# Four weight pieces in tile order at the end of the FFNs and of the gate stage, and tile 0 taken to its transposes before tile 1 at stage entries

## The chip, the core and the metric

One core of one Trainium2 chip runs the whole program. The metric is the device time of one launch in microseconds (us), the median over runs.

## What is computed

The reference runs two transformer blocks on 256 tokens of width 1024, all in float32. Cut to what the kernel's stages are:

```python
h = h + 0.5 * swiglu(rmsnorm(h, g0), w_gate, w_up, w_down)          # stage ffn0
h = h + concat(attention, gated_linear_attention)(rmsnorm(h) @ w_in) @ w_out   # mix0, its product "mix0o"
h = h + 0.5 * swiglu(rmsnorm(h, g2), ...)                           # ffn1
gate = sigmoid(rmsnorm(h, ple_gate_norm) @ ple_w_gate)              # ple
emb = rmsnorm(p @ ple_w_proj, ple_norm)                             # emb, a part of ple
h = h + gate * emb
x = h
x = x + rms_norm(ab_mixer(rms_norm(x)), g)                          # ab, its product "abo"
x = x + rms_norm(conv_ffn(rms_norm(x)), g)                          # ffn2
x = x + rms_norm(hgrn2_mixer(rms_norm(x)), g)                       # hg, its product "hgo"
x = x + rms_norm(conv_ffn(rms_norm(x)), g)                          # ffn3
```

`swiglu(x)` is `(silu(x @ w_gate) * (x @ w_up)) @ w_down`; `conv_ffn` puts a causal convolution over three tokens between the up product and the gate. The hidden width is 2816 in all four FFNs.

## The kernel before

**Precision.** Each float32 operand is split into a high part in a reduced format and a low part, the rest; each product is three matmuls (`three`, lines 292 to 294). ACT makes the high part of a weight piece with a copy (`split_hi`, line 272, output `whi`), VectorE the low part with a subtraction (`split_lo`, line 277, output `wlo`). A weight piece is 128 x 1024 numbers. SyncE loads two pieces at a time into `raw`. There are six places for pieces in `whi` and `wlo` (RING is 6), so `split_hi` of piece p waits until PE has counted piece p - 6 as used (semaphore `used`); `split_lo` waits for `hi_done`, PE for `lo_done`. All three counters go up in piece order, so the order of the pieces on ACT and VectorE is fixed.

**Tiles.** The 256 tokens are two tiles of 128 rows, t = 0 and 1. A product of width 1024 fills four PSUM banks, (t, b) in the order (0,0), (0,1), (1,0), (1,1), b being the half of the columns. One piece of such a product costs three matmuls of 512 columns per bank.

**A FFN** works in 11 groups of 256 hidden columns: four pieces for gate and up (`pe_gate_up`), then ACT and VectorE form the hidden values of the group (`act_hidden`, `dve_hidden`) and split them into `hidh` and `hidl` (lines 690 and 694, semaphore `hid_lo`), then two pieces for down (`pe_down`), which add to the four banks. The down product of a group runs one group late. The tail is written out: gate and up of groups 9 and 10, then down of groups 8 and 9, each piece over all four banks, and at last the two pieces of group 10 in tile order by `pe_last_pieces`: for each bank both pieces, so that tile 0's banks are complete before tile 1's. b stands for the tail's first piece in the code: down of group 8 are pieces b + 8 and b + 9, of group 9 b + 10 and b + 11, of group 10 b + 12 and b + 13. In ffn1 four transposes of the input p (`pe_turn_p`) stand before the last two.

**ple** computes `emb` (two pieces into banks 4 to 7) and the gate product (eight pieces into banks 0 to 3; the last two in tile order). The products abo, hgo and mix0o end with four pieces in tile order already.

**Stage entries.** Between two stages each engine runs its "between" function. On VectorE: `add(t)` adds the product to h (lines 448, 452 or 455), `gained(t, b)` multiplies h by the norm's gain (line 464). On ACT: `squares` sums the squares of h (line 354), `scale` multiplies by 1/rms (line 381), `act_turn` copies transposed values out of PSUM into `xh` (line 310); `dve_turn` makes `xl` of them (line 315). GpSimd turns the sum into 1/rms with three small operations (lines 413, 417, 420), in this order: those of the product's own norm for both tiles, then those of the next stage's norm. PE transposes a tile in eight instructions (line 300, 128 x 128) once it is scaled. In mix0, ple and ab (`TILE_FIRST`) PE then runs the next stage's first three pieces for tile 0 alone, transposes tile 1, runs the fourth piece for tile 0, and all four for tile 1. The other stages start once both tiles are turned. After abo, ffn2, hgo and ffn3 (`POST`) the product is normed before it is added: ACT sums its squares out of PSUM (`product_squares`), VectorE multiplies it by a gain (line 428).

F0, F1, ... are the next stage's first pieces, in the text below. Before, F0 to F3 are split in the tail of ffn0 and ffn1 and of ple, F0 to F2 in that of ffn2; for the other entries `LATE` puts F2 and F3 behind the entry. The order of work is written out by hand for each engine; each engine runs its own instructions strictly in this order.

The lines of ACT's entry that the steps touch:

```python
            for t, b in BANKS[:3]:
                product_squares(t, b)
            ...
            product_squares(1, 1)
            squares(0)
            scale(0, 0)
            scale(0, 1)
            squares(1)
            act_turn(act, X, 0, 0, 0)
            act_turn(act, X, 0, 1, 1)
            more_pieces(split_hi, act, X)
```

Of the kernel before, what the change touches and what calls it, by code (L numbers as in the profile page):

```python
# [89 lines left out]
def build(nc, A, out, numbered, stop=None):  # L90
# [3 lines left out]
    with ctx:  # L94
# [262 lines left out]
        def act_between(act, prev, X):  # L357
            def product_squares(t, b):
                if prev in POST:
                    act.wait_ge(*product_ready(prev, t, b))  # L360
                    act_squares(act, bank(2 * t + b), row_sums(prev)[0], t, b, f"{prev}.ps{t}{b}")
            for t, b in BANKS[:3]:
                product_squares(t, b)
            if prev == "ple":
                for t, b in BANKS:
                    act.wait_ge(*product_ready(prev, t, b))
                    nc.scalar.activation(cut(sgm, t, b), bank(2 * t + b), ACT.Sigmoid).then_inc(*steps.did("act", f"ple.g{t}{b}"))
# [5 lines left out]
            def squares(t):  # L373
                for b in range(2):
# [48 lines left out]
        def dve_between(dve, prev, X):  # L423
# [72 lines left out]

        def pe_between(pe, X, piece=None):


            for b in range(2):  # L500
                pe_turn(pe, X, 0, b, b, nrm, f"{X}.n0{b}")
# [28 lines left out]
        def pe_last_pieces(pe, X, p, parts, start=False):  # L530
# [83 lines left out]
        def pe_ffn(pe, n):  # L614
# [81 lines left out]
        def act_ffn(act, n, following):  # L696
# [31 lines left out]
            first_pieces(split_hi, act, following, (2,) if n == 2 else (2, 3))  # L728

        def dve_ffn(dve, n, following):  # L730
# [31 lines left out]
            first_pieces(split_lo, dve, following, (2,) if n == 2 else (2, 3))  # L762
# [1865 lines left out]
```

## Time and profile before

| what | value |
|---|---|
| runs | 1392.57, 1388.4, 1392.1 us; median 1392.1 |
| span of the profiled execution, first to last instruction | 1384.8 us |
| PE busy with matmuls | 1276.7 us, 92% of the span |
| VectorE, ACT, GpSimd busy | 64%, 49%, 14% |
| mean granted clock of TensorE | 0.960 |
| HBM | 207.6 MB read, 151 GB/s |

Of the profiled execution its span is given; the median of the runs is 7.3 us more, which is the start and the end around the span. PE works in nearly every slice of the span; the other engines prepare its operands. In a timeline row the number in square brackets is how long the engine was idle before that row, and behind the arrow stands what ended the wait. A row with x2 or more merges instructions that follow on one another. The granted clock is 1.00 at 2.4 GHz and 0.50 at 1.2 GHz.

### The profile page before, as it was taken

The numbers are of one execution on the slowest core, as the hardware profiler recorded it, in microseconds if no ns is written. First come the engines' busy times: TensorE is split into PE (matmuls) and PEld (weight loads), VectorE is DVE, ScalarE is ACT, GpSimd is POOL, SyncE is SP. The second block draws the span as 40 slices with busy tenths as digits, with TensorE's granted clock in tenths as the row PEclk, the third lists the DMA queues.
The fourth block names the chain that finished last, engine by engine and source line by source line (L and its number), as shares of the span: only waits on it lengthen the run. The fifth ranks groups of instructions, "written<-read, shape, count | busy, mean of one in ns | idle before, by whom it ended". The sixth has DMA issues, their size and how long they took to land.

```text
span 1384.8 us, 21385 instructions
## 1 busy us (share of the span) xinstructions
PE 1276.7 (92%) x8515; PEld 1175.0 (85%) x8515; DVE 886.7 (64%) x1127; ACT 674.7 (49%) x915; POOL 189.3 (14%) x181
## 2 busy tenths in 40 slices
PE   5999998878899999899989799999797879799998
PEld 5999997777899998689988699999696767799997
DVE  4554454697545545646666666667679897576666
ACT  5444444462544444645622545555696353555554
POOL 4000000331100000101425200000106261100000
PEclk9999999997999999979999899999898999899999
DMA  9855554212565554533312355555443134355540
GB/s 313 275 190 190 184 158 162 92 61 64 169 203 188 182 182 154 182 121 95 136 62 92 117 179 179 196 193 181 151 147 133 62 92 137 107 177 188 190 144 31
DMA packets 139419, 209.72 MB, mean 151 GB/s; under 512 B 9925, under 2 KB 101315, under 8 KB 139345
## 3 DMA queue, kind: packets, MB, share of 16 engines
q1 hardware_dynamic: 136080, 198.86, 43.3%
q0 software_dynamic: 2976, 9.23, 2.0%
q8 instruction: 52, 0.85, 0.2%
q10 hardware_dynamic: 288, 0.59, 0.1%
q14 instruction: 23, 0.18, 0.0%
HBM read 207.61 MB, written 1.05 MB: 151 GB/s over the span
## 4 chain that ended last, share of the span: by engine, by line
PE 77%; DVE 12%; ACT 5%; issue 3%; POOL 2%; DMA 1%; DVEq 0%; POOLq 0%; ACTq 0%
PE psum L292 23%; PE psum L293 23%; PE psum L294 23%; DVE arena L1142 1%; DVE arena L1154 1%; PE psum L300 1%; DVE arena L2232 1%; DVE arena L1152 1%; ACT arena L354 1%; PE psum L1838 1%; PE psum L1845 1%; DVE xl L315 1%; PE psum L1849 1%; ACT arena L381 1%; POOL small L420 1%
## 5 line engine op out<-in xcount | busy, mean ns | idle before, releaser
L292 PE MATMUL psum<-xh,whi 128*128 128x256 f32 x1696 | 485.3, 286 | 6.2 <-DVE wlo L277 3.0
L293 PE MATMUL psum<-xl,whi 128*128 128x256 f32 x1696 | 483.7, 285 | 0.0
L294 PE MATMUL psum<-xh,wlo 128*128 128x256 f32 x1696 | 483.5, 285 | 0.0
L277 DVE TENSOR_TENSOR wlo<-raw,whi 128x1024 fp32r<-128x1024 f32 x344 | 403.1, 1210 | 113.1 <-ACT whi L272 112.7
L272 ACT ACTIVATE whi<-raw 128x1024 fp32r<-128x1024 f32 x380 | 380.4, 1043 | 123.3 <-PE psum L294 123.2
L292 PEld LDWEIGHTS psum<-xh,whi 128*128 128x128 f32 x1696 | 329.6, 194 | 9.7 <-issue 6.3
L293 PEld LDWEIGHTS psum<-xl,whi 128*128 128x128 f32 x1696 | 329.5, 194 | 1.5
L294 PEld LDWEIGHTS psum<-xh,wlo 128*128 128x128 f32 x1696 | 329.3, 194 | 0.0
L292 PE MATMUL psum<-whi,xh 128*128 128x512 f32 (+2 forms) x336 | 134.1, 399 | 14.3 <-DVE xl L315 7.8
L292 PE MATMUL psum<-whi,hidh 128*128 128x512 f32 x360 | 140.6, 391 | 0.0
L293 PE MATMUL psum<-wlo,hidh 128*128 128x512 f32 x360 | 140.5, 390 | 0.0
L294 PE MATMUL psum<-whi,hidl 128*128 128x512 f32 x360 | 140.1, 389 | 0.0
L293 PE MATMUL psum<-wlo,xh 128*128 128x512 f32 (+2 forms) x336 | 129.9, 386 | 0.0
L294 PE MATMUL psum<-whi,xl 128*128 128x512 f32 (+2 forms) x336 | 129.7, 386 | 0.0
L678 DVE SCALAR_TENSOR_TENSOR arena<-psum,taps,arena 128x255 f32<-128x255 f32 (+1 forms) x176 | 72.7, 476 | 86.2 <-ACT arena L654 84.1
L413 POOL TENSOR_SCALAR small<-small 128x1 f32<-128x1 f32 x24 | 5.9, 246 | 820.8 <-ACT arena L354 820.5
L284 POOL TENSOR_TENSOR wlo<-raw,whi 128x1024 fp32r<-128x1024 f32 x36 | 93.6, 2601 | 112.6 <-DVE wlo L277 73.9
L292 PEld LDWEIGHTS psum<-whi,xh 128*128 128x128 f32 x336 | 67.3, 200 | 29.6 <-DVE xl L315 10.2
L654 ACT ACTIVATE arena<-psum,taps 128x256 f32<-128x256 f32 x88 | 42.6, 565 | 85.2 <-PE psum L294 85.2
L294 PEld LDWEIGHTS psum<-whi,hidl 128*128 128x128 f32 x360 | 67.6, 188 | 14.3
L292 PEld LDWEIGHTS psum<-whi,hidh 128*128 128x128 f32 x360 | 67.7, 188 | 13.1
L293 PEld LDWEIGHTS psum<-wlo,hidh 128*128 128x128 f32 x360 | 67.7, 188 | 12.7
(330 smaller groups left out, 1322.4 us busy)
## 6 DMA issues: line engine op xcount, KB each, us to landing
raw<-in_ffn_w_up SPq DMA_DIRECT2D x132, 512.0 KB, 5.0
raw<-in_ffn_w_down SPq DMA_DIRECT2D x88, 512.0 KB, 4.3
raw<-in_ffn_w_gate SPq DMA_DIRECT2D x44, 512.0 KB, 4.1
raw<-in_c_w_in SPq DMA_DIRECT2D x32, 512.0 KB, 4.5
raw<-in_ab_w_in SPq DMA_DIRECT2D x28, 512.0 KB, 4.8
raw<-in_w_in SPq DMA_DIRECT2D x18, 512.0 KB, 3.9
raw<-in_w_out SPq DMA_DIRECT2D x8, 512.0 KB, 5.2
raw<-in_ple_w_gate SPq DMA_DIRECT2D x8, 512.0 KB, 4.0
```

The source lines that it names most:

```text
L272: nc.scalar.activation(hi, r, ACT.Copy).then_inc(hi_done, 1)
L277: nc.vector.tensor_tensor(lo, r, hi.bitcast(F32), ALU.subtract).then_inc(lo_done, 1)
L284: nc.gpsimd.tensor_tensor(lo, r, hi.bitcast(F32), ALU.subtract).then_inc(lo_done, 1)
L292: nc.tensor.matmul(pe_out, sh, mh, start=start, stop=False, skip_group_check=True)
L293: nc.tensor.matmul(pe_out, sh, ml, start=False, stop=False, skip_group_check=True)
L294: return nc.tensor.matmul(pe_out, sl, mh, start=False, stop=stop, skip_group_check=True)
L300: last = nc.tensor.transpose(bank(to, c * P, P), tile[:, t, b * BANK + c * P:b * BANK + c * P + P], ident)
L315: nc.vector.tensor_tensor(lo, src, hi.bitcast(F32), ALU.subtract).then_inc(*steps.did("dve", f"{X}.xl{t}{b}"))
L354: nc.scalar.activation(cut(nrm, t, b), src, ACT.Square, accum_out=total[:, 2 * t + b:2 * t + b + 1])\
L381: nc.scalar.activation(cut(nrm, t, b), cut(nrm, t, b), ACT.Identity, scale=r[:, t:t + 1])\
L654: last = nc.scalar.activation(cg[:, q, j, c, :], psum[:, 4 + 2 * q + c, 256 * j:256 * j + 256], ACT.Identity, scale=tap(n, 2, f), bias=tap ...
L678: last = nc.vector.scalar_tensor_tensor(y, psum[:, 4 + 2 * q + c, 256 * j:256 * j + SEQ - lag], tap(n, k, g * 2 + (FC * j + c)), y, ALU.mu ...
```

## The change

1. FFN tails: after the down pieces of group 8, the four pieces of groups 9 and 10 run in tile order, bank by bank. PE now waits for group 10's hidden values (`ready`) within the first bank.
2. ple ends with four pieces in tile order (`first = 4` everywhere). The transposed p goes into `xh[:, 4:6]` and `xl[:, 4:6]` rather than into `hidh[:, 1]`, and in ple ACT waits for the end of `emb` before it writes the second half of tile 0 into `xh`. PE transposes tile 0 between emb's two pieces.
3. Into mix0, ple and ab: F2 and F3 are no longer split in the tail. ACT splits F2 after tile 0's scaling and F3 after tile 0 is turned; of tile 1's squares the first half stands ahead of tile 0's turns, the second behind. VectorE splits F2 before it adds tile 1, and F3 after tile 0's `xl`.
4. `squares(0)` stands ahead of `product_squares(1, 1)`, and VectorE's `gained(0, ...)` ahead of `prepare(1)`. Sigmoid of ple's gate is computed for tile 0 and tile 1 apart (`gate(t)`).
5. F2 of hg is split behind the entry (LATE of ffn2 is now (2, 3)).

```diff
@@ act_between
-            if prev == "ple":
-                for t, b in BANKS:
-                    act.wait_ge(*product_ready(prev, t, b))
-                    nc.scalar.activation(cut(sgm, t, b), bank(2 * t + b), ACT.Sigmoid).then_inc(*steps.did("act", f"ple.g{t}{b}"))
+            gate(0)
...
-            product_squares(1, 1)
             squares(0)
+            if prev in POST:
+                product_squares(1, 1)
             scale(0, 0)
             scale(0, 1)
-            squares(1)
-            act_turn(act, X, 0, 0, 0)
-            act_turn(act, X, 0, 1, 1)
+            if X in TILE_FIRST:
+                first_pieces(split_hi, act, X, (2,))
+                gate(1)
+                squares(1, (0,))
+                act_turn(act, X, 0, 0, 0)
+                if X == "ple":
+                    act.wait_ge(used, 2 * first_slot["ple"])
+                act_turn(act, X, 0, 1, 1)
+                squares(1, (1,))
+                first_pieces(split_hi, act, X, (3,))
+            else:
+                squares(1)
+                act_turn(act, X, 0, 0, 0)
+                act_turn(act, X, 0, 1, 1)
@@ dve_between
-            if prev in POST or prev == "ple":
-                prepare(1)
             gained(0, 0)
             gained(0, 1)
+            if X in TILE_FIRST:
+                first_pieces(split_lo, dve, X, (2,))
+            prepare(1)
             add(1)
             if X in TILE_FIRST:
                 dve_turn(dve, X, 0, 0, 0)
                 dve_turn(dve, X, 0, 1, 1)
+                first_pieces(split_lo, dve, X, (3,))
@@ pe_last_pieces
                     if (t, b) == (0, 0):
+                        if n in ready:
+                            pe.wait_ge(*ready[n])
                         pe.wait_ge(lo_done, p + n + 1)
@@ pe_out_last
-            first = 6 if part == "ple" else 4
+            first = 4
@@ pe_ffn
-            for m in range(2):
-                pe_down(pe, n, GROUPS - 3 + m, m, b + 8 + 2 * m, 0)
+            pe_down(pe, n, GROUPS - 3, 0, b + 8, 0)
+            pe.wait_ge(hid_lo, n * GROUPS + GROUPS - 1)
             if n == 1:
                 pe_turn_p(pe)
-            pe.wait_ge(hid_lo, n * GROUPS + GROUPS)
-            pe_last_pieces(pe, X, b + 12, [(hidh[:, 0, c, :], hidl[:, 0, c, :]) for c in range(2)])
+            pe_last_pieces(pe, X, b + 10, [(hidh[:, q, c, :], hidl[:, q, c, :]) for q in (1, 0) for c in range(2)],
+                           ready={2: (hid_lo, n * GROUPS + GROUPS)})
@@ act_ffn, dve_ffn the same with split_lo
-            first_pieces(split_hi, act, following, (2,) if n == 2 else (2, 3))
@@ act_turn_p
-            act.wait_ge(used, 2 * (first_slot["emb"] - 1))
-            nc.scalar.activation(hidh[:, 1], bank(6).rearrange("p (c t) -> p c t", c=2), ACT.Copy).then_inc(*steps.did("act", "emb.xh"))
+            act.wait_ge(used, tail_at(2 * first_slot["ffn1"]) + 8)
+            nc.scalar.activation(xh[:, 4:6, :], bank(6).rearrange("p (c t) -> p c t", c=2), ACT.Copy).then_inc(*steps.did("act", "emb.xh"))
@@ pe_ple
                 last.then_inc(used, 1)
+                if c == 0:
+                    pe_turn_first(pe, "ple")
@@ act_ple, dve_ple the same with split_lo
-            first_pieces(split_hi, act, "ab", (0, 1, 2, 3))
+            first_pieces(split_hi, act, "ab", (0, 1))
@@
-        LATE = {"x": (0, 1, 2, 3), "mix0o": (2, 3), "abo": (2, 3), "ffn2": (3,), "hgo": (2, 3)}
+        LATE = {"x": (0, 1, 2, 3), "mix0o": (2, 3), "abo": (2, 3), "ffn2": (2, 3), "hgo": (2, 3)}
```

PE at the end of ffn2. Before, the wait for the last hidden group (`hid_lo`) stands behind both down pieces of group 9 over all four banks; here are the last six rows up to it:

```order
L292 MATMUL psum<-whi,hidh 128x512
L293 MATMUL psum<-wlo,hidh 128x512
L294 MATMUL psum<-whi,hidl 128x512
L292 MATMUL psum<-whi,hidh 128x512 [waits lo_done,hid_lo]
L293 MATMUL psum<-wlo,hidh 128x512
L294 MATMUL psum<-whi,hidl 128x512
```

Now, from the first matmul of group 9's down product on:

```order
L292 MATMUL psum<-whi,hidh 128x512 [waits lo_done,hid_lo]
L293 MATMUL psum<-wlo,hidh 128x512
L294 MATMUL psum<-whi,hidl 128x512
L292 MATMUL psum<-whi,hidh 128x512 [waits lo_done]
L293 MATMUL psum<-wlo,hidh 128x512
L294 MATMUL psum<-whi,hidl 128x512
L292 MATMUL psum<-whi,hidh 128x512 [waits lo_done,hid_lo]
L293 MATMUL psum<-wlo,hidh 128x512
L294 MATMUL psum<-whi,hidl 128x512
```

Between the wait for group 9's values and that for group 10's there are now 6 matmuls; before there are 24. The tails of the other three FFNs read the same but for ffn1, where four transposes of p stand ahead.

ACT at the entry into mix0 (`whi` rows are splits of weight pieces, `arena,small<-h` the squares, `arena<-arena,small` the scaling, `xh` the turns). Before:

```order
L272 ACTIVATE whi<-raw 128x1024 x4
L354 ACTIVATE arena,small<-h 128x512 x2
L381 ACTIVATE arena<-arena,small 128x512 x2
L354 ACTIVATE arena,small<-h 128x512 x2
L310 ACTIVATE xh<-psum 128x4x128 x2
L381 ACTIVATE arena<-arena,small 128x512 x2
L310 ACTIVATE xh<-psum 128x4x128 x2
```

Now:

```order
L272 ACTIVATE whi<-raw 128x1024 x2
L354 ACTIVATE arena,small<-h 128x512 x2
L384 ACTIVATE arena<-arena,small 128x512 x2
L272 ACTIVATE whi<-raw 128x1024
L354 ACTIVATE arena,small<-h 128x512
L310 ACTIVATE xh<-psum 128x4x128 x2
L354 ACTIVATE arena,small<-h 128x512
L272 ACTIVATE whi<-raw 128x1024
L384 ACTIVATE arena<-arena,small 128x512 x2
L310 ACTIVATE xh<-psum 128x4x128 x2
```

Two of the four splits have moved behind the scaling of tile 0, one of them ahead of the first turn, and one square of tile 1 still stands ahead of both turns of tile 0.

VectorE at the same entry (`h` rows are the adds, `arena<-h,gain` the gains). Before:

```order
L277 TENSOR_TENSOR wlo<-raw,whi 128x1024 x4
L448 SCALAR_TENSOR_TENSOR h<-psum,h 128x512 x2
L464 TENSOR_TENSOR arena<-h,gain 128x512 x2
L448 SCALAR_TENSOR_TENSOR h<-psum,h 128x512 x2
L315 TENSOR_TENSOR xl<-psum,xh 128x4x128 x2
L464 TENSOR_TENSOR arena<-h,gain 128x512 x2
L315 TENSOR_TENSOR xl<-psum,xh 128x4x128 x2
```

Now:

```order
L277 TENSOR_TENSOR wlo<-raw,whi 128x1024 x2
L463 SCALAR_TENSOR_TENSOR h<-psum,h 128x512 x2
L479 TENSOR_TENSOR arena<-h,gain 128x512 x2
L277 TENSOR_TENSOR wlo<-raw,whi 128x1024
L463 SCALAR_TENSOR_TENSOR h<-psum,h 128x512 x2
L315 TENSOR_TENSOR xl<-psum,xh 128x4x128 x2
L277 TENSOR_TENSOR wlo<-raw,whi 128x1024
L479 TENSOR_TENSOR arena<-h,gain 128x512 x2
L315 TENSOR_TENSOR xl<-psum,xh 128x4x128 x2
```

The split of F2 now stands between tile 0's gains and tile 1's adds.

## Rows read from the trace of the kernel before

**Rows 1.** The page: busy time of the engines, share of the span, instructions

```profile
PE 1276.7 (92%) x8515; PEld 1175.0 (85%) x8515; DVE 886.7 (64%) x1127; ACT 674.7 (49%) x915; POOL 189.3 (14%) x181
```

**Rows 2.** Waits of PE: line waited for, us in total, times, longest

```profile
PE psum L300 <- ACT arena L381: 42.0, 11, 10.6
```

**Rows 3.** Timeline, end of ffn2, PE: start, us, line, op, [idle before <-releaser]

```profile
968.88 0.39 PE L292 MATMUL psum<-whi,hidh 128*128 128x512 f32 x1
...
979.08 0.39 PE L292 MATMUL psum<-whi,hidh 128*128 128x512 f32 x1
```

**Rows 4.** Timeline, end of ffn2, VectorE

```profile
972.26 0.68 DVE L694 TENSOR_TENSOR hidl<-arena,hidh 128x512 fp32r<-128x512 f32 x1
```

**Rows 5.** Timeline, end of ffn3, PE and VectorE

```profile
1369.48 0.39 PE L292 MATMUL psum<-whi,hidh 128*128 128x512 f32 x1
...
1371.51 0.68 DVE L694 TENSOR_TENSOR hidl<-arena,hidh 128x512 fp32r<-128x512 f32 x1
```

**Rows 6.** Timeline, end of ffn0, PE and VectorE

```profile
198.61 0.69 DVE L694 TENSOR_TENSOR hidl<-arena,hidh 128x512 fp32r<-128x512 f32 x1 [3.38 <-ACT hidh L690]
...
199.05 0.39 PE L292 MATMUL psum<-whi,hidh 128*128 128x512 f32 x1
```

**Rows 7.** Timeline, entry into mix0, all engines

```profile
206.91 0.62 ACT L354 ACTIVATE arena<-h 128x512 f32<-128x512 f32 x1
...
209.18 1.34 ACT L381 ACTIVATE arena<-arena,small 128x512 f32<-128x512 f32 x2 [1.55 <-POOL small L420]
...
209.96 1.27 PE L300 MATMUL psum<-const,arena 128*128 128x128 f32 x8 [1.23 <-ACT arena L381]
...
211.65 1.06 ACT L310 ACTIVATE xh<-psum 128x512 fp32r<-128x512 f32 x2
...
213.60 0.79 PE L292 MATMUL psum<-whi,xh 128*128 128x512 f32 x1 [2.37 <-DVE xl L315]
```

**Rows 8.** Windows, PE alone: stretch, us, PE busy, granted clock, DMA share, GB/s

```profile
585.70:599.20 13.50, 11.42 (x42) 0.50 0.34 119
700.30:703.20 2.90, 0.09 (x2) 1.00 1.00 309
705.10:708.50 3.40, 3.05 (x14) 0.50 0.02 5
1141.00:1143.70 2.70, 0.00 (x0) 1.00 0.02 5
1143.80:1147.20 3.40, 2.99 (x25) 1.00 0.00 0
```

**Rows 9.** Timeline, ple: entry, ACT's and VectorE's splits, tile 1's first piece

```profile
557.14 2.01 ACT L272 ACTIVATE whi<-raw 128x1024 fp32r<-128x1024 f32 x2
...
558.14 0.50 PE L292 MATMUL psum<-whi,xh 128*128 128x512 f32 x1 [1.57 <-DVE xl L315]
...
559.20 2.36 DVE L277 TENSOR_TENSOR wlo<-raw,whi 128x1024 fp32r<-128x1024 f32 x2
...
564.97 0.50 PE L292 MATMUL psum<-whi,xh 128*128 128x512 f32 x1 [0.19 <-DVE xl L315]
...
568.51 4.89 DVE L277 TENSOR_TENSOR wlo<-raw,whi 128x1024 fp32r<-128x1024 f32 x6
```

**Rows 10.** Timeline, entry into ab, ACT and PE

```profile
577.27 1.28 ACT L367 ACT_TABLE_LOAD   x1
...
586.10 1.97 PE L300 MATMUL psum<-const,arena 128*128 128x128 f32 x8 [4.51 <-ACT arena L381]
...
589.75 0.38 PE L292 MATMUL psum<-whi,xh 128*128 128x16 f32 x1 [1.68 <-DVE xl L315]
```

**Rows 11.** Timeline, entry into ffn2, GpSimd and PE

```profile
775.05 0.58 POOL L420 TENSOR_TENSOR small<-small 128x1 f32<-128x1 f32 x1
...
782.27 0.86 POOL L420 TENSOR_TENSOR small<-small 128x1 f32<-128x1 f32 x1
...
783.94 0.48 PE L300 MATMUL psum<-const,arena 128*128 128x128 f32 x1 [4.63 <-ACT arena L381]
```

More of the change, by code:

```diff
@@ L361, in product_squares, with gate @@
                     act_squares(act, bank(2 * t + b), row_sums(prev)[0], t, b, f"{prev}.ps{t}{b}")
+            def gate(t):
+                if prev == "ple":
+                    for b in range(2):
+                        act.wait_ge(*product_ready(prev, t, b))
+                        nc.scalar.activation(cut(sgm, t, b), bank(2 * t + b), ACT.Sigmoid)\
+                            .then_inc(*steps.did("act", f"ple.g{t}{b}"))
             for t, b in BANKS[:3]:
                 product_squares(t, b)
-            if prev == "ple":
-                for t, b in BANKS:
-                    act.wait_ge(*product_ready(prev, t, b))
-                    nc.scalar.activation(cut(sgm, t, b), bank(2 * t + b), ACT.Sigmoid).then_inc(*steps.did("act", f"ple.g{t}{b}"))
+            gate(0)
             if X is None:
@@ L371, in act_between, with squares @@
             total, _, r = row_sums(X)
-            def squares(t):
-                for b in range(2):
+            def squares(t, halves=(0, 1)):
+                for b in halves:
                     wait_h(act, prev, t, b)
@@ L495, in dve_between, with pe_turn_first, pe_between @@
             dve_turn(dve, X, 1, 1, 3)
-        def pe_between(pe, X, piece=None):
+        def pe_turn_first(pe, X):
             for b in range(2):
                 pe_turn(pe, X, 0, b, b, nrm, f"{X}.n0{b}")
+        def pe_between(pe, X, piece=None):
+            if X != "ple":
+                pe_turn_first(pe, X)
             if piece:
@@ L528, in pe_piece, with pe_last_pieces @@
                 last.then_inc(used, 1)
-        def pe_last_pieces(pe, X, p, parts, start=False):
+        def pe_last_pieces(pe, X, p, parts, start=False, ready={}):
             for t, b in BANKS:
@@ L761, in dve_ffn @@
                 dve_turn_p(dve)
-            first_pieces(split_lo, dve, following, (2,) if n == 2 else (2, 3))
         def rows(a):
@@ L1398, in act_turn_p @@
             act.wait_ge(*after("emb.T"))
-            act.wait_ge(used, 2 * (first_slot["emb"] - 1))
-            nc.scalar.activation(hidh[:, 1], bank(6).rearrange("p (c t) -> p c t", c=2), ACT.Copy).then_inc(*steps.did("act", "emb.xh"))
+            act.wait_ge(used, tail_at(2 * first_slot["ffn1"]) + 8)
+            nc.scalar.activation(xh[:, 4:6, :], bank(6).rearrange("p (c t) -> p c t", c=2), ACT.Copy).then_inc(*steps.did("act", "emb.xh"))
         def dve_turn_p(dve):
             dve.wait_ge(*after("emb.xh"))
-            nc.vector.tensor_tensor(hidl[:, 1], bank(6).rearrange("p (c t) -> p c t", c=2), hidh[:, 1].bitcast(F32), ALU.subtract)\
+            nc.vector.tensor_tensor(xl[:, 4:6, :], bank(6).rearrange("p (c t) -> p c t", c=2), xh[:, 4:6, :].bitcast(F32), ALU.subtract)\
                 .then_inc(*steps.did("dve", "emb.xl"))
@@ L1415, in pe_ple @@
                     tok, col = slice(t * P, t * P + P), slice(b * BANK, b * BANK + BANK)
-                    last = three(bank(4 + 2 * t + b), hidh[:, 1, c, tok], hidl[:, 1, c, tok], wh[:, 0, col], wl[:, 0, col],
+                    last = three(bank(4 + 2 * t + b), xh[:, 4 + c, tok], xl[:, 4 + c, tok], wh[:, 0, col], wl[:, 0, col],
                                  start=(c == 0), stop=(c == 1))
                 last.then_inc(used, 1)
+                if c == 0:
+                    pe_turn_first(pe, "ple")
             pe_between(pe, "ple", lambda t, k: pe_out(pe, "ple", k, tile=t))
@@ L1450, in dve_ple @@
             out_splits(split_lo, dve, "ple", (4, 5, 6, 7))
-            first_pieces(split_lo, dve, "ab", (0, 1, 2, 3))
+            first_pieces(split_lo, dve, "ab", (0, 1))
         ab_p = {"small": 2 * first_slot["ab"]}
```

## The prediction

> **What bounds the kernel now.** The page first: PE runs matmuls in 92% of the span [rows 1], so time can be won or lost only where PE waits or its clock is low. The list of waits next: the largest, 42.0 us in 11 waits, is PE before the transposes (line 300) for ACT's scaling (line 381) at the stage entries [rows 2]. The change aims there. Then the timelines of the entries and of the four FFN tails, since the change makes PE ask for things earlier in the tails; last the windows, for the clock.
>
> A piece costs PE three matmuls per bank. At the end of ffn2 the 16 such triples from 968.88 to the one that starts at 979.08 stand 10.20 / 15 = 0.68 us apart [rows 3]. So two pieces give 1.36 us a bank and four 2.72 us: with four pieces in tile order tile 0 is complete 5.4 us before PE's last matmul instead of 2.7. E is the end of PE's last matmul of a product; offsets are from E.
>
> **The change part by part**
>
> *Tails of ffn2 and ffn3: +2.7 us each.* Both pieces of group 10 now run within the first bank, 1.36 us after the start of group 9's product. In ffn2 that start is 968.88, so PE asks for group 10's `hidl` at 970.24; VectorE delivers it at 972.26 + 0.68 = 972.94 [rows 3, 4]: 2.7 us of idle PE. Before, the question came at 974.32, after eight triples, and found it done. In ffn3 the matmul that stands where PE will ask starts at 1369.48, and `hidl` ends at 1371.51 + 0.68 = 1372.19 [rows 5]: 2.7 us again. Nothing in front of that subtraction changed in either queue. Behind E all of ffn3's end hangs on bank (1,1) as before, so nothing comes back there.
>
> *Tails of ffn0 and ffn1: +0.3.* In ffn0 PE asks at 199.05, `hidl` ends at 198.61 + 0.69 = 199.30 [rows 6]: 0.3. In ffn1 the same 0.3 is covered by the four transposes of p, half of a row of eight that takes 1.27 [rows 7]: 0.
>
> *Into mix0: -0.2.* Before, the second square of tile 0 starts at 206.91, scaling at 209.18, transposes at 209.96 after 1.23 idle (E = 208.73), turns at 211.65, and PE's first matmul at 213.60, E + 4.9 [rows 7]. Now bank (0,1) is ready at E - 5.4; add 0.7, squares, and from the second square's start to the scaling 2.27 as before, put the two scalings at E - 2.3 to E - 1.0. Transposes follow the last matmul at once: the wait of 1.23 goes. But the turns don't follow: ACT first splits F2 (1.0, half of [rows 9]'s 2.01) to E + 0.1, VectorE splits F2 behind it (1.2, half of 2.36) to E + 1.35, only then adds half 0 of tile 1 (0.7) to E + 2.0, and ACT's square of that (0.65) stands ahead of both turns: they run from E + 2.75, 1.06 long, and from the turns' start to PE's first matmul lie 1.95 us as before: E + 4.7. The stall is late again at another place: PE idles between transposes and first matmul. F3 and tile 1's scaling (to E + 8.8) are ready when PE has done three pieces (3 x 1.36).
>
> *Into ple: +1.6.* Before, PE's first matmul stands at 558.14 and tile 1's first piece at 564.97, 6.8 later [rows 9]. Now emb's second piece covers the first turn, but the second turn waits for emb's end, E + 6.5 (emb 8 x 0.68 = 5.44, and some 1.04 for the eight transposes when nothing comes between them); turn 0.6 and `xl` 0.7 give E + 7.85, where it was (558.14 less 1.57 idle, 1.04 and 5.44 makes E 550.1, so E + 8.0): no gain worth a term. Behind it one square, F3, F4 and F5 follow on ACT; on VectorE F3, two gains (1.3), F4, F5. F3 is done at E + 10.05, PE wants it at 9.3: waits 0.8. F4 is done at 12.45, PE wants it at 11.5: waits 1.0. With tile 0's fourth piece and the turns of tile 1 as before, its first piece follows at E + 16.3 instead of E + 14.8 (564.97): 1.5 to 1.6.
>
> *End of ple: +0.7.* P4 to P7 are now all wanted within 2.04 us of the first. Before, VectorE ends P7 some 2.7 after PE takes up P4 (its row of six splits, two of them small, starts at 568.51 [rows 9]: four of 1.15 end at 573.1; PE takes up P4 at 564.97 + 5.44 = 570.4); both ends shift alike. 2.7 - 2.0 = 0.7.
>
> *Into ab: -0.6.* Before, the transposes came at 586.10 after 4.51 idle (E = 581.59) and the first matmul at 589.75, E + 8.15 [rows 10]. Now tile 0's two sigmoids, products and adds run behind the banks' ends at E - 8.2 and E - 5.4, the squares end at E - 2.0, and with GpSimd's 1.6 scaling is over at E + 0.85; then ACT: F2 and two sigmoids of 0.55 to E + 2.95; VectorE: F2 to E + 3.1, two products and one add of 0.6 to E + 4.95; square, turns, `xl` as at mix0: E + 7.5. Sigmoid is now cut in two with squares, scaling and a copy between. The trace loads a table before the first sigmoid only (1.28) and none before the squares behind it [rows 10], and the order has 35 table loads before and now, so I take 0. The Trainium skill, ScalarE: Activation LUTs, section on table sets, tells to batch by set and names copy and identity, not square, as in every set; were square outside, two loads would be added, about 2.6 us by the row.
>
> *Into ffn2, hg, ffn3: -0.1 each, -0.3.* ACT squares tile 0 earlier, but GpSimd takes the product's norm of both tiles first, so its last chain still starts behind E. It is at work without a break before the scaling; its last step took 0.86 there against 0.58 elsewhere [rows 11]. At best the chain falls from 2.0 to 1.2 us (each step as short as alone), a gain of 0.8 each; at worst 0. VectorE's tile-1 adds now stand beside it instead of the gains, so I take 0.1. The Trainium skill, SBUF — State Buffer, Who interferes with whom, says that a VectorE instruction with two SBUF inputs holds off a GpSimd one that reads SBUF; the adds have two as well, so by it the gain is nearer 0 than 0.8.
>
> *F2 behind hg's entry: 0.* PE wants it two pieces after the start, some 5 us later.
>
> *Clock: +1.7.* The two new 2.7 us holes lie in dense work. A hole of 2.9 us at 700.30 was followed by 3.4 us at 0.50, one of 2.7 at 1141.00 by 1.00 [rows 8]. I count one of two: 3.4 us at half speed lose 1.7. Ends: 0 and 3.4. At mix0 (the first matmul takes 0.79 against 0.39 [rows 6, 7]) and ab (13.5 us at 0.50 [rows 8]) I expect the same as before, since PE idles 3.6 and 5.9 us in one piece there.
>
> **Sum:** 2.7 + 2.7 + 0.3 - 0.2 + 1.6 + 0.7 - 0.6 - 0.3 + 1.7 = +8.6. The profiled span of 1384.8 becomes 1393.4; the median of 1392.1, 7.3 above it, becomes **1400.7 us**.
>
> **Rivals**
> - *The entries give more back.* GpSimd's chain shortens fully (3 x 0.7 = 2.1 more), ple's waits are half as long (1.2), no clock loss (1.7): 1395.7. For it: nothing is left in front of the chain but GpSimd's own steps. Against: the 0.86.
> - *No slower: the clock stays up at mix0 and ab.* If transposes right behind the last matmul keep the clock, mix0 wins 1.7 (a low stretch of 3.4 us as at 705.10) and ab 5.7 (half of 11.42 busy) [rows 8]: 8.6 - 1.7 (holes forgiven likewise) - 7.4 = -0.5, 1391.6 us. It decides from a PE hole of some 3.6 us leaving the clock up; 1.57 us at 558.14 did, 2.9 did not.
> - *More clock loss.* Both holes and the waits of ple bring low stretches: +3.4 on the forecast, 1404.1.
> - *The wait is no longer than in ffn0*: if the conv tails had their values in time, 5.4 and the clock's 1.7 fall away, +1.5 and 1393.6; rows 4 and 5 speak against it.
>
> **How the numbers follow.** Forecast 0.64, entries give back 0.14, clock stays up 0.08, more clock loss 0.10, values in time 0.04. The low end takes ends of the unknown costs: forecast minus 1.7 (clock), minus 2.1, minus 2.3 (ple) is 1394.6; the high end 1404.1 plus half of the 4.2 us by which the runs differ, 1406. Range 1394.5 to 1406. About 0.3% (4.2 us) is what a measurement of this kernel can tell from no change: 1387.9 to 1396.3. 'Give back' stands at the edge and is halved between slower and same, 'clock stays up' between same and faster, 'in time' is same 0.03 and faster 0.01. Slower 0.64 + 0.10 + 0.07 = 0.81, same 0.07 + 0.04 + 0.03 = 0.14, faster 0.05.
>
> **What would show it.** In the list of waits a new one of PE (line 292, hidh) for VectorE's `hidl` line, 2 x 2.7 and 0.3. At mix0 no idle before the transposes and 3.6 us before the first matmul; at ab 5.9. In ple waits of 0.8 and 1.0 for `wlo`. Scaling at E + 3.8 in ffn2, hg and ffn3. It is wrong if PE's tail in ffn2 has no hole, or if `xl` of tile 0 is ready within 3 us of E at mix0.

## The result and the profile after

The changed kernel takes **1394.24 us** (median of 20 runs, 1392.49 to 1400.01); the kernel before, run beside it, 1390.01 us (20 runs, 1387.11 to 1393.77). The ratio is 1.0041, 95% interval 1.0029 to 1.0053: slower by 0.3 to 0.5%, 4.2 us by the medians. The forecast was 1400.7 us, +8.6; the range began at 1394.5, so the measured median lies 0.3 us below its low end.

| | before | after |
|---|---|---|
| median beside each other, us | 1390.01 | 1394.24 |
| profiled execution: time, us | about 1386.9 | 1399.46 |
| profiled execution: span, us | 1384.8 | 1397.4 |
| its mean granted clock of TensorE | 0.960 | 0.956 |

The page of after, engines' busy time (answers to [rows 1]):

```profile
PE 1281.2 (92%) x8515; PEld 1176.9 (84%) x8515; DVE 887.6 (64%) x1127; ACT 674.1 (48%) x915; POOL 189.1 (14%) x181
```

(The time of the execution profiled before is its span and the 2.0 to 2.1 us by which each run's time stands above its span, as in 1399.46 over 1397.4.) No engine has more instructions; PE's busy time is 4.5 us more, at a mean clock of 0.956 against 0.960. The list of waits of after (line waited for, us in total, times, longest; answers to [rows 2]):

```profile
PE psum L300 <- ACT arena L384: 36.7, 10, 10.8
...
PE psum L292 <- DVE xl L315: 14.4, 8, 5.9
...
PE psum L292 <- DVE hidl L716: 5.2, 2, 2.6
...
PE psum L292 <- DVE wlo L277: 4.3, 4, 3.0
```

and of before:

```profile
PE psum L292 <- DVE xl L315: 9.2, 8, 2.4
...
PE psum L292 <- DVE wlo L277: 3.0, 1, 3.0
```

Here most of the change can be read. The wait it aimed at fell by 5.3, from 42.0 to 36.7 us. The wait of the next instruction on the path, PE's first matmul for `xl`, rose by 5.2, from 9.2 to 14.4. The wait for `wlo` rose by 1.3, all of it in ple. And a wait that was not there before came in, 5.2 us in two, for `hidl`. Its two places, PE and VectorE at the end of ffn2, then of ffn3 (timeline of after; answers to [rows 3, 4] and [rows 5]):

```profile
976.36 0.39 PE L294 MATMUL psum<-whi,hidl 128*128 128x512 f32 x1
...
978.59 0.68 DVE L716 TENSOR_TENSOR hidl<-arena,hidh 128x512 fp32r<-128x512 f32 x1
...
979.33 0.50 PE L292 MATMUL psum<-whi,hidh 128*128 128x512 f32 x1 [2.58 <-DVE hidl L716]
```

```profile
1381.15 0.69 DVE L716 TENSOR_TENSOR hidl<-arena,hidh 128x512 fp32r<-128x512 f32 x1
...
1381.89 0.50 PE L292 MATMUL psum<-whi,hidh 128*128 128x512 f32 x1 [2.58 <-DVE hidl L716]
```

The entry into mix0 (timeline of after; answers to [rows 7]):

```profile
208.16 1.34 ACT L384 ACTIVATE arena<-arena,small 128x512 f32<-128x512 f32 x2 [1.56 <-POOL small L435]
...
209.40 1.05 ACT L272 ACTIVATE whi<-raw 128x1024 fp32r<-128x1024 f32 x1
...
210.40 1.04 PE L300 MATMUL psum<-const,arena 128*128 128x128 f32 x8
210.47 1.23 DVE L277 TENSOR_TENSOR wlo<-raw,whi 128x1024 fp32r<-128x1024 f32 x1 [3.06 <-ACT whi L272]
211.62 1.28 DVE L463 SCALAR_TENSOR_TENSOR h<-psum,h 128x512 f32<-128x512 f32 x2
212.34 0.63 ACT L354 ACTIVATE arena<-h 128x512 f32<-128x512 f32 x1 [1.89 <-DVE h L463]
...
212.96 1.07 ACT L310 ACTIVATE xh<-psum 128x512 fp32r<-128x512 f32 x2
...
214.92 0.50 PE L292 MATMUL psum<-whi,xh 128*128 128x512 f32 x1 [3.48 <-DVE xl L315]
```

Tile 0 is scaled before PE has finished, and the transposes follow the last matmul without a gap. Then the chain F2 on ACT, F2 on VectorE, add, square, turn, `xl` stands in front of PE, which waits 3.48 us. ple and ab (timelines of after, PE; answer to [rows 9] and [rows 10]):

```profile
562.83 0.50 PE L292 MATMUL psum<-whi,xh 128*128 128x512 f32 x1 [1.41 <-DVE xl L315]
...
564.92 0.50 PE L292 MATMUL psum<-whi,xh 128*128 128x512 f32 x1 [0.44 <-DVE wlo L277]
...
567.26 0.50 PE L292 MATMUL psum<-whi,xh 128*128 128x512 f32 x1 [0.68 <-DVE wlo L277]
...
571.36 0.50 PE L292 MATMUL psum<-whi,xh 128*128 128x512 f32 x1 [0.20 <-DVE xl L315]
```

```profile
588.93 1.27 PE L300 MATMUL psum<-const,arena 128*128 128x128 f32 x8 [0.22 <-ACT arena L384]
596.12 0.38 PE L292 MATMUL psum<-whi,xh 128*128 128x16 f32 x1 [5.92 <-DVE xl L315]
```

And the entry into ffn2, GpSimd, then PE (timeline of after; answers to [rows 11]):

```profile
786.75 0.56 POOL L435 TENSOR_TENSOR small<-small 128x1 f32<-128x1 f32 x1
787.39 0.75 POOL L428 TENSOR_SCALAR small<-small 128x1 f32<-128x1 f32 x1
788.31 0.57 POOL L432 TENSOR_SCALAR small<-small 128x1 f32<-128x1 f32 x1 [0.17 <-POOL small L428]
788.97 0.55 POOL L435 TENSOR_TENSOR small<-small 128x1 f32<-128x1 f32 x1
...
790.33 1.97 PE L300 MATMUL psum<-const,arena 128*128 128x128 f32 x8 [4.76 <-ACT arena L384]
```

Since PE's list of matmuls has the same 8515 in both kernels, the time from one matmul's start to another's can be laid side by side. The places that the change touches (worked out from the starts in the two traces, us; E is again the end of the last matmul before an entry):

| from, to | before | after | difference |
|---|---|---|---|
| ffn0: first matmul of the fourth-last piece, to mix0's first matmul | 15.91 | 15.87 | -0.04 |
| ple: emb's first matmul, to the gate product's first | 8.05 | 7.94 | -0.11 |
| ple: that one, to tile 1's first piece | 6.83 | 8.53 | +1.70 |
| ple: P4's first matmul, to ab's first matmul | 19.20 | 19.14 | -0.06 |
| ffn2: fourth-last piece, to hg's transposes | 15.79 | 18.70 | +2.91 |
| ffn3: fourth-last piece, to its last matmul's start | 10.65 | 13.55 | +2.90 |
| E to the transposes of ffn2, hg, ffn3 | 4.63, 4.75, 4.63 | 4.76, 4.75, 4.76 | +0.13, 0, +0.13 |

These sum to +7.6 us. The two profiled spans differ by 12.6; the rest lies in stages whose instructions the change leaves alone. 1.2 us of it are in the first 25 us. 3.4 are between tile 1's first piece of mix0 and the end of ffn1's body (320.2 us instead of 316.7; in it the body of mix0 took 134.6 instead of 131.8 us, ffn1's body 179.5 instead of 178.3), where the profile of after has more stretches at half the clock. These 3.4 are not the change's: over the twelve traces of this document the stretch takes 316.5 to 317.4 us in eight and 319.6 to 320.2 in four. The kernel before is short, but its variants in trials 2 and 9 are long; the changed kernel is long, but its variants in trials 7 and 8 are short.

### The profile page after: what moved, and what is told of

Its sections match the earlier page's. It is cut to its first block, busy times and chain, and to the rows that moved or that the text cites. A ratio compares the mean times of both kernels' runs of the same rounds, so it can differ in the third digit from the quotient of the medians.

```text
span 1397.4 us, 21385 instructions
## 1 busy us (share of the span) xinstructions
PE 1281.2 (92%) x8515; PEld 1176.9 (84%) x8515; DVE 887.6 (64%) x1127; ACT 674.1 (48%) x915; POOL 189.1 (14%) x181
## 4 chain that ended last, share of the span: by engine, by line
PE 74%; DVE 15%; ACT 5%; issue 3%; POOL 2%; DMA 1%; DVEq 0%; POOLq 0%; ACTq 0%
PE psum L292 22%; PE psum L293 22%; PE psum L294 22%; DVE wlo L277 2%; DVE arena L1162 1%; DVE arena L1174 1%; PE psum L300 1%; DVE arena L2254 1%; DVE arena L1172 1%; DVE arena L700 1%; PE psum L1860 1%; ACT whi L272 1%; PE psum L1867 1%; POOL small L325 1%; ACT arena L354 1%
## 5 line engine op out<-in xcount | busy, mean ns | idle before, releaser
L292 PE MATMUL psum<-whi,xh 128*128 128x512 f32 (+2 forms) x344 | 138.3, 402 | 20.8 <-DVE xl L315 13.0
L293 PE MATMUL psum<-wlo,hidh 128*128 128x512 f32 x352 | 137.4, 390 | 0.0
L294 PE MATMUL psum<-whi,hidl 128*128 128x512 f32 x352 | 137.0, 389 | 0.0
L293 PE MATMUL psum<-wlo,xh 128*128 128x512 f32 (+2 forms) x344 | 133.7, 389 | 0.0
L294 PE MATMUL psum<-whi,xl 128*128 128x512 f32 (+2 forms) x344 | 133.0, 387 | 0.0
L294 PEld LDWEIGHTS psum<-whi,xl 128*128 128x128 f32 x344 | 68.9, 200 | 13.2
L293 PEld LDWEIGHTS psum<-wlo,xh 128*128 128x128 f32 x344 | 69.3, 201 | 10.9
```

The source lines that it names most:

```text
L292: nc.tensor.matmul(pe_out, sh, mh, start=start, stop=False, skip_group_check=True)
L293: nc.tensor.matmul(pe_out, sh, ml, start=False, stop=False, skip_group_check=True)
L294: return nc.tensor.matmul(pe_out, sl, mh, start=False, stop=stop, skip_group_check=True)
```

## The experiments

Theory after the result: the loss is the two holes of 2.6 us and ple's late `wlo`; the entries give nothing, because of the order of work on another engine. Rivals: the entries themselves lose; or the clock makes the difference. Ten kernels, in three sets (trials 1 to 4, 5 to 7, 8 to 10), each beside the kernel before, whose median was 1389.74, 1387.86 and 1388.49 us in them (23 runs each). The changed kernel's 1394.24 was taken beside 1390.01, so across sets the ratios compare better than the times.

**1. The conv FFNs' ends back to two pieces** (all else as changed; under `n < 2` stands the change's four-piece tail):

```diff
+            if n < 2:
...
+            else:
+                for m in range(2):
+                    pe_down(pe, n, GROUPS - 3 + m, m, b + 8 + 2 * m, 0)
+                pe.wait_ge(hid_lo, n * GROUPS + GROUPS)
+                pe_last_pieces(pe, X, b + 12, [(hidh[:, 0, c, :], hidl[:, 0, c, :]) for c in range(2)])
```

> The changed kernel with the tails of ffn2 and ffn3 back at two pieces in tile order; ffn0, ffn1, ple and all entries stay changed. Theory (the conv tails' wait for the last hidden group is most of the loss): the two PE waits of 2.6 us for hidl are gone, 5.2 us less than the changed kernel, so about 0 to 2 us over the kernel before. Rival (the wait moves on to the next entry, or comes from the clock): at most 2 us less than the changed kernel.

Measured: 1390.98 us (12 runs), ratio 1.0025 [1.0005, 1.0044], 3.3 us under the changed kernel. The wait for `hidl` is gone and ffn3's end takes 10.65 us again. That lies between the 5.2 of the theory and the 2 of the rival; the two places alone give 4.8. They are less than 5.8 because hg's entry got 1.0 longer without the early tile 0 (timeline, PE; the row in the changed kernel had 4.75):

```profile
986.20 1.97 PE L300 MATMUL psum<-const,arena 128*128 128x128 f32 x8 [5.75 <-ACT arena L384]
```

So the order of the change at this entry needs four pieces to be no worse than the old one: the hole's 2.9 us bought 1.0.

**2. The reverse: the kernel before, with four pieces at the ends of ffn2 and ffn3 only.**

> The kernel before with nothing but the tails of ffn2 and ffn3 in four pieces. Theory: two PE waits of 2.6 us for hidl, 5 us slower than before. Rival (a hole brings a low stretch of the clock too): 7 us or more. Rival (earlier tile 0 at hg's entry pays the hole back): 2 us or less.

Measured: 1402.28 us (6 runs), ratio 1.0084 [1.0057, 1.0111]: 12.5 us by the medians, far more than the theory's 5. Both holes are there, of 2.57 and 2.58 us (timeline, PE):

```profile
977.72 0.50 PE L292 MATMUL psum<-whi,hidh 128*128 128x512 f32 x1 [2.57 <-DVE hidl L704]
...
1386.45 0.80 PE L292 MATMUL psum<-whi,hidh 128*128 128x512 f32 x1 [2.58 <-DVE hidl L704]
```

The first matmul behind the second hole takes 0.80 instead of 0.50 us. The windows behind the two holes (stretch, us, PE busy, granted clock, DMA share, GB/s), of this kernel:

```profile
977.90:981.30 3.40, 3.40 (x16) 1.00 0.94 311
1386.50:1389.90 3.40, 3.40 (x8) 0.52 0.00 0
```

and of the changed one:

```profile
979.40:982.80 3.40, 3.40 (x15) 1.00 0.90 296
1382.00:1385.40 3.40, 3.40 (x15) 1.00 0.00 0
```

The same hole is followed by the low clock at one place and not at the other. Over the five traces with these holes (the changed kernel, this one, and trials 3, 4 and 8) the low clock followed none of ffn2's five and three of ffn3's five; where it did, ffn3's end took 1.35 to 1.5 us more (14.90 to 15.05 against 13.55).

The clock is not all. From ffn2's fourth-last piece to hg's transposes this kernel takes 21.15 us, 5.4 more than the kernel before, where the changed kernel takes 2.9 more: the transposes start 7.23 us behind E instead of 4.75. Here F2 of hg is still split in the tail, as in the kernel before. Its place in the ring comes free only in the last bank, and ACT stands before it while tile 0's product is already complete (timeline, ACT, of this kernel and of the changed one):

```profile
985.59 1.06 ACT L272 ACTIVATE whi<-raw 128x1024 fp32r<-128x1024 f32 x1 [7.38 <-PE psum L294]
986.56 0.58 ACT L354 ACTIVATE arena<-psum 128x512 f32<-128x512 f32 x1
```

```profile
981.03 0.60 ACT L354 ACTIVATE arena<-psum 128x512 f32<-128x512 f32 x1 [1.21 <-PE psum L294]
```

The first square of tile 0's product comes 1.0 us before E (987.53) here and 8.2 before it (989.18) in the changed kernel. So four pieces at this end need step 5 of the change, F2 behind hg's entry. No trial moved F2 alone, but the row shows what ACT waited for. Both ends together are 9.8 us more than before; the rest lies in stages outside the edit, in this trace 3.0 us of it in the stretch of mix0 and ffn1 named above.

**3. ple entered as before** (ffn1 ends with two pieces in tile order, p split into hidden's buffer, F2 and F3 in ffn1's tail, no transposes between emb's pieces; a part of the edit):

```diff
-                if c == 0:
-                    pe_turn_first(pe, "ple")
...
                 act_turn_p(act)
+                first_pieces(split_hi, act, following, (2, 3))
```

> The changed kernel with ffn1's tail and the entry into ple as before (p in hidh, F2 and F3 split in the tail, tile 0 transposed behind emb); the end of ple stays at four pieces. Theory: the waits for wlo in ple (0.8 and 1.0 us) are gone, 1.5 us less than the changed kernel; PE's first gate matmul still stands some 8 us behind ffn1's last. Rival (ple's loss comes from its four-piece end): no difference at the entry, all of the loss left.

Measured: from ple's first matmul to tile 1's first piece 6.84 us instead of 8.53, as in the kernel before. The total does not show it: 1397.89 us (6 runs), ratio 1.0059 [1.0035, 1.0082]. Its runs are 1391.4 at a mean clock of 0.960, 1394.3 at 0.957 and four of 1397.7 to 1398.8 at 0.954 to 0.956; the changed kernel took 1393.9 to 1394.6 in its runs at 0.960. At 0.960 the trial is some 3 us shorter, but that is a single run of it, and at 0.957 it is no shorter (1394.3 against 1393.9). The place is settled, the total isn't.

**4. F2 split behind tile 0's turned copies, at mix0 and ab:**

```diff
             if X in TILE_FIRST:
-                first_pieces(split_hi, act, X, (2,))
+                if X == "ple":
+                    first_pieces(split_hi, act, X, (2,))
                 gate(1)
...
-                first_pieces(split_hi, act, X, (3,))
+                first_pieces(split_hi, act, X, (3,) if X == "ple" else (2, 3))
```

and the same for `split_lo` on VectorE.

> The changed kernel with the split of F2 moved behind tile 0's turns on ACT and VectorE, in mix0 and ab only. Theory (F2's split in front of tile 1's add holds up tile 0's turns): PE's hole behind the transposes shrinks at mix0 from 3.5 to about 1.3 us, at ab from 5.9 to about 4.1; 4 us less than the changed kernel, and up to 1.7 more at mix0 if the clock then stays at 2.4 GHz. Rival (the turns wait for tile 1's product itself, or the time comes back before tile 1's transposes): holes unchanged, or the total within 1 us of the changed kernel.

Measured: 1393.8 us (12 runs), ratio 1.0021 [1.0003, 1.0038]. The total is 0.4 us under the changed kernel by the medians and some 3 by the ratios, not clearly the 4 of the theory; the places are. At mix0 PE's idle falls from 3.48 to 1.57 us (timeline, PE), and now the clock stays up; behind the 3.48 us of the changed kernel it had not (windows: of this kernel first, of the changed one second):

```profile
212.07 0.50 PE L292 MATMUL psum<-whi,xh 128*128 128x512 f32 x1 [1.57 <-DVE xl L315]
```

```profile
212.20:215.60 3.40, 3.40 (x15) 1.00 0.00 0
216.50:219.90 3.40, 3.27 (x17) 1.00 1.03 371
```

```profile
216.50:219.90 3.40, 3.40 (x10) 0.51 0.55 163
```

From mix0's transposes to the transposes of tile 1 it is 3.2 us less (1.9 of idle, 1.3 of clock). At ab the hole falls from 5.92 to 4.32, which does not change the clock behind it much. So F2, put first in the queues, held the turned copies back by 1.9 us at mix0 and 1.6 at ab; the 1.57 and 4.32 that are left have other links.

**5. The parts that gain, together:** four pieces in ffn0 only, F2 late at mix0 and ab, ple's F2 and F3 in ffn1's tail with p in hidden's buffer, but tile 0's transposes still between emb's two pieces.

> The kernel after with only the parts kept that the segments of the traces showed to be gains: ffn0's last group in four pieces; ffn1, ffn2 and ffn3 end with two pieces in tile order (no wait for hidl); piece F2 of mix0 and ab split behind tile 0's turned copies; ple entered as before with emb's product in hidden's buffer, its pieces F2 and F3 split in ffn1's tail, but tile 0's transposes still between emb's two pieces. Theory 'the loss sits in the two holes of 2.6 us and in the late emb product of ple, the rest of the order is a small gain': against the kernel before the sum is mix0 -3.2 (as e4 showed), entry of ab -1.6, ple's hole of 1.6 us gone -1.5, ffn0 +0.3, entries of ffn2, hg and ffn3 +0.3: about -5.7, so a ratio near 0.996, 1384 to 1386 us against 1390. Rival 'time is given back by the clock: whoever removes holes meets a lower granted clock elsewhere': ratio 0.999 to 1.001, with segments that are shorter where I say and stretches of half clock elsewhere.

Measured: 1387.36 us (12 runs) against 1387.86, ratio 0.9998 [0.9987, 1.0009]: no difference. The places did as expected: mix0's first matmul comes 2.45 us behind E (4.87 before), ple's hole is gone (8.05 to 6.81), ab 17.61 instead of 19.20. But hg's entry costs 1.0 more, as in trial 1, which my expectation missed, and ab's body took 1.3 us more, with one stretch at half clock of 6.8 us where the kernel before had 3.4 (from 699.1 here, from 705.1 there). The rival said such a thing; one profile each can't tell it from the differences between runs.

**6. Trial 5 with GpSimd's order changed at the entries of ffn2, hg and ffn3:** the next stage's root for tile 0 ahead of the product's root for tile 1.

```diff
+            if post:
+                first(prev, "ps", 0)
+                rest(prev, "ps", 0)
+                first(prev, "ps", 1)
+            if X is not None:
+                first(X, "ss", 0)
+                rest(X, "ss", 0)
+            if post:
+                rest(prev, "ps", 1)
+            if X is not None:
+                first(X, "ss", 1)
+                rest(X, "ss", 1)
```

(`first` is line 428's step, `rest` those of lines 432 and 435 of the changed kernel.)

> e5 with one more edit, the order of GpSimd's small steps at the entries of ffn2, hg and ffn3: the reciprocal root of the next stage's tile 0 is made ahead of the product's root of tile 1, instead of behind it. Theory 'at these three entries ACT and VectorE had moved tile 0 ahead, but the change gave nothing there (+0.13, 0, +0.13 us) because GpSimd's order held tile 0's scaling behind the product of tile 1': the transposes of tile 0 start 1.5 to 2.3 us earlier at each entry (from last matmul to first transpose 4.76 to about 2.5 to 3.3) and the stage's first matmul, which waits for both tiles, by 0 to 2 us; sum -2 to -6 against e5. Rival 'the first matmul hangs on tile 1, whose chain only gets longer': the first transposes are earlier, the first matmul is not, or is 0.5 us later: 0 to +1.5 against e5.

Measured: **1380.06 us** (6 runs), ratio 0.9942 [0.9930, 0.9954], 7.3 us under trial 5. GpSimd and PE at ffn2's entry (timeline):

```profile
773.63 0.56 POOL L433 TENSOR_TENSOR small<-small 128x1 f32<-128x1 f32 x1
...
775.00 1.27 PE L300 MATMUL psum<-const,arena 128*128 128x128 f32 x8 [1.55 <-ACT arena L384]
779.69 1.97 PE L300 MATMUL psum<-const,arena 128*128 128x128 f32 x8 [3.42 <-ACT arena L384]
```

The root for the scaling is done at E + 0.7 (E is 773.45) instead of E + 3.9, the transposes start 1.55 us behind E instead of 4.76, and the first matmul 8.81 behind it instead of 11.43, at ffn2 and at ffn3 alike; at hg 11.50 instead of 13.24. These are 7.0 us together, more than the theory's 2 to 6. At ffn2 3.2 us are won up to tile 0's transposes and 2.6 up to the first matmul: from the one to the other it is 7.3 us instead of 6.7.

**7. Three pieces in tile order at the ends of ffn2 and ffn3.**

> The kernel after with ffn2 and ffn3 ending with three pieces in tile order instead of four: PE has 15 matmuls of the last pieces before it needs hidl instead of 6, 9 x 0.213 = 1.9 us more cover. Theory 'the hole is the arrival of hidl against PE's order, nothing else': the hole of 2.58 us at each of the two ends is 0.6 to 0.7 us, and the segment from the fourth-last piece to the next transposes is 16.4 to 16.7 instead of 18.7 (two pieces: 15.8); the total 3.5 to 4 us under the kernel after, ratio near 1.001 to 1.003. Rival 'TensorE is idle there for another reason (hidl later because SBUF or VectorE is slower next to matmuls in that order)': the hole stays over 1.5 us.

Measured: 1388.98 us (12 runs), ratio 1.0015 [0.9997, 1.0033], as expected. The hole is 0.54 and 0.55 us (timeline, PE, end of ffn2):

```profile
973.62 0.50 PE L292 MATMUL psum<-whi,hidh 128*128 128x512 f32 x1 [0.54 <-DVE hidl L723]
```

Nine more matmuls in front of the wait, 0.23 us each in the dense row, are 2.04: 2.58 - 2.04 = 0.54. So the hole is the arrival of `hidl` against PE's order; its length leaves nothing for another cause. From the fourth-last piece to hg's transposes it is 16.32 us.

**8 and 9. GpSimd's new order alone**, on the changed kernel and on the kernel before:

> The kernel after, unchanged but for the order of GpSimd's small steps at the entries of ffn2, hg and ffn3 (root of the next stage's tile 0 ahead of the product's root of tile 1). Theory 'GpSimd's order is what held the gain of the change's order on ACT and VectorE': from the last matmul of the stage before to the stage's first matmul 8.8 us instead of 11.4 at ffn2 and ffn3, as in the trial before, and 9.5 to 11.5 instead of 12.2 at hg (with four pieces tile 0's product is complete earlier than with two); sum -5.5 to -7.5 against the kernel after, ratio to the kernel before 0.998 to 1.000. Rival 'the gain of 7.3 us came from a quieter clock in that trial': the three stretches are shorter, the total is not, ratio over 1.002.

> The kernel before, unchanged but for the same new order of GpSimd's steps. Theory 'it takes both: GpSimd's order alone gives nothing, because ACT makes tile 0's squares behind the product's squares of tile 1 and VectorE scales tile 1's product first': from last matmul to first matmul within 0.5 us of 11.3, 12.2 and 11.3, or up to 1 us longer, since tile 1's product root now waits for tile 0's squares; ratio 0.999 to 1.003. Rival 'GpSimd's order alone was the brake': 2 us or more shorter at each, ratio under 0.997.

Measured on the changed kernel: 1387.45 us (12 runs), ratio 1.0017 [0.9990, 1.0043], and from E to the first matmul 8.82, 9.63 and 8.82 us (11.43, 12.23 and 11.43 without it). Against the changed kernel's own 1394.24 the medians say -6.8 us, the theory said -5.5 to -7.5; the ratio's interval is wide since four of its runs took 1398.6 to 1400.4. By the ratios (1.0017 against 1.0041) it is 3.3 us, so the total stands between theory and rival; the three places, 7.8 us together, are what settles it. Measured on the kernel before: 1388.07 us (12 runs), ratio 0.9996 [0.9983, 1.0010], and 11.43, 12.32 and 11.43 us (11.31, 12.24, 11.31): nothing. PE's transposes at ffn2's entry, trial 8 first, then trial 9 (timeline, PE):

```profile
780.61 1.27 PE L300 MATMUL psum<-const,arena 128*128 128x128 f32 x8 [1.55 <-ACT arena L384]
```

```profile
788.16 1.97 PE L300 MATMUL psum<-const,arena 128*128 128x128 f32 x8 [4.27 <-ACT arena L381]
```

It takes both: ACT and VectorE in the order of the change, and GpSimd in one that lets them.

**10. Trial 6 with three pieces in ffn2 only.**

> The trial with the kept parts and GpSimd's new order (1380.1 us), with ffn2 alone ending in three pieces in tile order instead of two. Theory 'more pieces in tile order give hg's entry an earlier tile 0, and three cost a hole of 0.7 us': the stretch from the fourth-last piece of ffn2 to hg's first matmul was 22.5 us; now the hole adds 0.85 and the entry gives back 1.3 to 2.0: 21.4 to 22.1; total -0.4 to -1.1, near 1379.4. Rival 'the entry hangs on tile 1 by now': the entry gives under 0.5 us back, total +0.3 to +0.9.

Measured: **1379.51 us** (6 runs), ratio 0.9930 [0.9914, 0.9947]. From ffn2's fourth-last piece to hg's first matmul 22.08 us instead of 22.54; the entry takes 10.20 us from E instead of 11.50. It is the fastest kernel here, 0.5 us ahead of trial 6, which six runs each do not tell apart for sure.

## Why the prediction was right, and where it was not

**The sign and the main terms held.** "Tails of ffn2 and ffn3: +2.7 us each" measured +2.9. The matmul that waits starts 2.97 us behind the one before it instead of 0.23, so it is 2.74 late, as I had worked out (the hole shows as 2.58, since it counts from the end of a matmul and matmuls overlap); and a row that starts again loses another 0.16 (the next one starts 0.34 us later, and some at 0.24), which I had left out. Trials 1, 2 and 7 make and remove the hole and show that it is PE's order against the arrival of `hidl`. "Into ple: +1.6" measured +1.7 by two stalls of 0.44 and 0.68 us (I had 0.8 and 1.0; each costs 0.3 beyond the idle time shown); trial 3 takes it back. ffn0's tail with "into mix0" measured -0.04 where I had 0.3 - 0.2 = +0.1: the tail cost 0.5 and the entry gave 0.5; the hole of 3.48 there was foretold as 3.6 with its chain, and trial 4 shows that F2 is the link in it. The hole at ab, 5.92, was foretold as 5.9, and ple's end and ab came to +0.69 and -0.75 where I had +0.7 and -0.6.

**Entries of ffn2, hg and ffn3: "at best 0.8 each, I take 0.1"** measured +0.13, 0 and +0.13, the wrong sign. The reason given, that GpSimd takes the product's norm of both tiles first, was the right one, but I bounded the gain by the length of GpSimd's steps and left its order untouched. Trials 6, 8 and 9 show that this order was worth 7 us. The step of 0.86 us takes 0.55 after the change, but the first of the same chain takes 0.75 now. The Trainium skill, SBUF — State Buffer, section Who interferes with whom, on VectorE instructions with two SBUF inputs that hold off GpSimd, agrees: the 0.75 starts beside VectorE's adds of tile 1, the 0.55 behind their end, and the chain as a whole takes 2.1 us where it took 2.0. No trial here tells this apart from another cause.

**ScalarE's table:** the sigmoids of tile 1 behind squares, scalings and a copy brought no load; the trace of after has one load at the gate's line, of 1.28 us, and 35 in all as before. By the rule weighed in the prediction (the Trainium skill, ScalarE: Activation LUTs, table sets) that was open for the square; the traces answer it: before and after, squares behind sigmoids bring no load, so square ran on the sigmoid's table.

**"Clock: +1.7"** is the term that was sized worst. None of the two holes was followed by the low clock in the changed kernel's profile, and 3 of 10 were over all traces with them. A fair term would have been 2 x 0.3 x 1.4 = 0.8. At mix0 and ab the clock fell as before, as I had said.

**The size.** I forecast +8.6; the places sum to +7.6; the medians differ by 4.2, just under half of the forecast, and the ratio says 5.7. But for the low clock behind a hole, the places repeat from trace to trace within some 0.1 us; the totals don't. The runs of one kernel fall in groups by their mean granted clock: the kernel before took 1384.0 and 1384.2 us at 0.962 to 0.963, mostly 1387 to 1390 at 0.956 to 0.959, and 1391.8 to 1393.6 at 0.952 to 0.953; the changed one 1392.5 to 1393.4 at 0.961 to 0.962, 1393.7 to 1394.6 at 0.957 to 0.960, 1398.2 to 1400.0 at 0.955 to 0.956. At 0.962 the two are 8.6 us apart (one run of the kernel before), at 0.957 some 6. Of the 20 runs of each, 8 lie in the upper group, 6.9 us apart by their medians; the other 12 lie 4.9 apart. The traces show where a part of the groups comes from: the stretch of mix0 and ffn1 comes in two lengths 3 us apart, and hg from its first matmul to the fourth-last piece of its product takes 175.0 to 175.3 us in seven traces and 177.2 to 178.2 in five, of both kernels' variants. What decides it, and why the totals show 5 to 7 of the 7.6, stays open.

**The level.** "7.3 above it" was a wrong reading. Each run's time is 2.0 to 2.1 us above its span, so the execution profiled before took about 1386.9 us for its 1384.8; the other 5 were that it came from a faster group than the median of 1392.1. Twenty runs gave 1390.0. With 2 us in place of 7.3 the forecast would have been about 1395.5.

**The rivals.** "The wait is no longer than in ffn0" (1393.6) came nearest in its number by luck: the holes of 2.58 us rule it out. "Entries give more back" (1395.7) was near too, and the entries gave nothing. "More clock loss" (1404.1) did not come; the low clock followed neither hole in the changed kernel's profile. "The clock stays up" did not come at mix0 with a hole of 3.48 us; in trial 4, with 1.57 us there, it did, and shows what it is worth: 1.3 us of the 3.2 at this one place.

**"F2 behind hg's entry: 0"** held (the transposes there came 4.75 us behind E before and after), but the reason why the step is needed was overlooked: in trial 2, with four pieces and F2 left in the tail, they come 7.23 behind it.

## What to carry to other kernels

Work that is moved ahead on two engines gains only if the third one in the chain moves with it: where a tile's way to PE runs ACT, VectorE, GpSimd, ACT, look at the order of each queue, and at the smallest one first. Asking for a value earlier is free only down to the point at which its producer delivers; count the matmuls in front of the wait (here six were 2.58 us too early, fifteen 0.54), and take as many pieces in tile order as that allows (trial 10: three, 0.45 us won at its place). If a tail holds its pieces longer, look at what waits for their places: a split there stands before all later work of its engine (7.38 us of ACT in trial 2). If a stall goes at one instruction, look in the list of waits for where the same microseconds came back (42.0 to 36.7, and 9.2 to 14.4).

## What the runs showed that I had not expected

- One kernel's runs differ in steps, with the mean granted clock: about 0.85 us for each 0.001 (1384.0 us at 0.963 and 1393.4 at 0.952, the kernel before). A change of 1.7 us can be read at its place in one trace while the totals of six runs point the other way (trial 3).
- An idle stretch of 2.57 to 2.59 us in dense work was followed by half the clock 3 times in 10, by full clock 7 times, with the same instructions around it. At mix0 one of 1.57 us was not, in four traces; one of 3.48 to 3.49 was, in all five.
- A gap of 2.58 us in a dense row of matmuls costs 2.9: 0.3 us beyond the idle time that the timeline shows.
